# Masked probability copies on another engine, sample attention in pairs, cache requests and late keys reordered

**Profiler page.** How to read it: one execution, slowest core, us unless ns; L and a number is a source line. 1 busy time by engine, 2 the same in 40 slices (tenths; PEclk the granted TensorE clock), 3 DMA queues, 4 the chain that set the end, 5 groups by cost and what they waited for, 6 DMA issues and landing times.

```text
span 2488.3 us, 45073 instructions; the slowest of 8 cores (2468.9 to 2488.3 us)
## 1 busy us (share of the span) xinstructions
PE 2435.5 (98%) x16056; PEld 1349.2 (54%) x16056; DVE 1542.7 (62%) x3440; ACT 658.0 (26%) x2133; POOL 158.7 (6%) x292
## 2 busy tenths in 40 slices
PE   5999999999999999999999999999999999999997
PEld 4644444444456555555444655555544666666643
DVE  0366666666772666666587266666668546666587
ACT  0223223321222323232131133323312223333210
POOL 2000000000000000000000000000000000000100
PEclk9999999999999999999999999999999999999999
DMA  9644544447574544545765855555665755555652
GB/s 145 95 80 72 84 73 82 72 85 204 172 199 86 87 76 85 91 76 87 143 191 157 149 84 94 90 96 92 89 179 180 171 109 100 100 99 98 120 205 106
DMA packets 217084, 286.34 MB, mean 115 GB/s; under 512 B 151408, under 2 KB 169968, under 8 KB 206048
## 3 DMA queue, kind: packets, MB, share of 16 engines
q0 software_dynamic: 56064, 151.41, 37.0%
q1 hardware_dynamic: 160064, 131.86, 20.1%
q10 hardware_dynamic: 736, 0.20, 0.0%
HBM read 357.25 MB, written 45.78 MB: 162 GB/s over the span
## 4 chain that ended last, share of the span: by engine, by line
PE 91%; DMA 4%; DVE 3%; issue 1%; POOL 0%; ACT 0%; DVEq 0%; SPq 0%; ACTq 0%; POOLq 0%
PE ps L562 65%; PE ps L663 18%; PE ps L764 3%; PE ps L614 2%; PE ps L595 2%; DMA sb_scr<-lnb 1%; DMA sb_bufA<-xt 1%; DMA sb_bufA<-wout 1%; PE ps L660 1%; DMA sb_bufB<-wout 1%; DVE sb_bufA L1083 0%; DVE sb_scr L1101 0%; DVE sb_PTm L967 0%; DVE sb_bufA L1091 0%; DVE sb_scr L1122 0%
## 5 line engine op out<-in xcount | busy, mean ns | idle before, releaser
L562 PE MATMUL ps<-sb_bufA,sb_wbuf 128*128 128x400 bf16 (+5 forms) x4640 | 849.7, 344 | 0.0
L562 PE MATMUL ps<-sb_bufB,sb_wbuf 128*128 128x432 bf16 (+8 forms) x4864 | 804.1, 327 | 1.8 <-DVE sb_bufA L1188 1.8
L562 PEld LDWEIGHTS ps<-sb_bufA,sb_wbuf 128*128 128x128 bf16 x4640 | 446.1, 98 | 391.1 <-issue 10.3
L562 PEld LDWEIGHTS ps<-sb_bufB,sb_wbuf 128*128 128x128 bf16 x4864 | 466.9, 98 | 328.9 <-issue 11.5
L807 ACT ACTIVATE sb_Sf<-sb_Sf,sb_negm 128x129 f32<-128x129 f32 x608 | 236.9, 392 | 254.2 <-DVE sb_negm L976 253.4
L1261 POOL DMA_DIRECT2D sb_wbuf<-win x199 | 105.8, 532 | 1986.7 <-PE ps L562 1534.3
L663 PE MATMUL ps<-sb_wres,sb_bufB 128*128 128x512 bf16 x960 | 220.5, 379 | 3.7 <-DVE sb_bufA L1050 3.7
L663 PE MATMUL ps<-sb_wres,sb_bufA 128*128 128x512 bf16 x864 | 199.8, 381 | 2.7 <-DVE sb_bufB L1050 2.7
L913 ACT ACTIVATE sb_scr<-ps 128x432 f32<-128x432 f32 (+6 forms) x192 | 97.8, 510 | 298.2 <-PE ps L562 298.0
L1197 DVE TENSOR_TENSOR sb_scr<-sb_scr,ps 128x480 f32<-128x480 f32 (+7 forms) x96 | 55.8, 581 | 179.3 <-PE ps L562 179.2
L1210 DVE SCALAR_TENSOR_TENSOR sb_scr<-sb_scr,ps 128x432 f32<-128x432 f32 (+6 forms) x96 | 55.6, 580 | 172.4 <-ACT sb_scr L913 172.0
(11 more groups left out here) (182 smaller groups left out, 1940.3 us busy)
## 6 DMA issues: line engine op xcount, KB each, us to landing
sb_wbuf<-win POOLq DMA_DIRECT2D x199, 512.0 KB, 5.6
sb_wres<-wout POOLq DMA_DIRECT2D x48, 512.0 KB, 7.8
xres<-sb_bufA SPq DMA_DIRECT2D x20, 1024.0 KB, 5.1
sb_bufB<-xres SPq DMA_DIRECT2D x18, 1024.0 KB, 5.6
sb_bufA<-xin SPq DMA_DIRECT2D x11, 1024.0 KB, 5.0
xres<-sb_bufB SPq DMA_DIRECT2D x10, 1024.0 KB, 5.3
sb_bufA<-xres SPq DMA_DIRECT2D x9, 1024.0 KB, 6.0
y<-sb_bufB SPq DMA_DIRECT2D x8, 1024.0 KB, 3.9
```

The costliest lines, as they stand in the source:

```text
L562: ins = h.matmul(ps[bank][:, 0:n], lhsT=w[:, kc, :], rhs=hcols(l, kc, s, n), start=(kc == 0), stop=(kc == 15))
```

**Timings so far.**

| what | before |
|---|---|
| time, median of 3 | 2489.43 us (2488.62 to 2499.17) |
| profiled execution, its own time | 2489.82 us |
| span of the slowest core (core 3) | 2488.3 us |
| spans of cores 0 to 7 | 2478.7, 2468.9, 2470.8, 2488.3, 2470.9, 2480.8, 2480.1, 2486.2 us |
| TensorE busy | 2435.5 us (98%) |
| VectorE busy | 1542.7 us (62%) |
| ScalarE busy | 658.0 us (26%) |
| GpSimd busy | 158.7 us (6%) |
| mean granted TensorE clock, core 3 | 0.995 |

**Reference program.**

```python
def combine(x, o_att, o_conv, g_att, g_conv, w_out, ln_g, ln_b):
    mix = jnp.concatenate([o_att * jax.nn.silu(g_att), o_conv * jax.nn.silu(g_conv)], axis=-1)
    out = jnp.einsum('btm,md->btd', mix, w_out)
    return layer_norm(DEEPNORM_ALPHA * x + out, ln_g, ln_b)

for l in range(DEPTH):                                  # DEPTH 4, D_MODEL 2048
    q, k, v, g_a, b_g, u, g_c = split_projection(xp, w_in[l])   # u = c_gate * h_conv
    o_att = prompt_window_attention(q, k, v, sinks[l])  # window 128, 16 heads x 64, 4 KV heads
    cy, c_state = causal_conv(u, conv_w[l], zeros)      # width 3
    xp = combine(xp, o_att, b_g * cy, g_a, g_c, w_out[l], ln_g[l], ln_b[l])
    q, k, v, g_a, b_g, u, g_c = split_projection(xs, w_in[l])
    o_att, k_buf, v_buf = sample_window_attention(q, k, v, cache_k[l], cache_v[l], sinks[l])
    cy, c_state = causal_conv(u, conv_w[l], state_conv[l])
    xs = combine(xs, o_att, b_g * cy, g_a, g_c, w_out[l], ln_g[l], ln_b[l])
# attention: softmax(q.k/8 - slope*dist, with one sink logit per head) . v
# prompts (2, 4096, 2048) with 16 meta tokens ahead; samples (32, 4, 2048), caches of 128 keys
```

**Patch.** The two masked copies (M) of every attention group move from VectorE's stream into GpSimd's, which now walks through ORDER too and requests each weight where TensorE has passed the item that frees its buffer. In layers 0 to 2 the last but one group's PV moves behind the first segment of the output stage and the last group's PV one segment later. The samples' attention works on two samples at once, on 128 partitions, in PSUM banks 3, 5 and 6. GpSimd waits for the late weight before it requests the caches. The first halves' and second halves' V projections of layers 1 to 3 both come ahead of the third piece of K, and staging for the new K and V rows moves into another scratch buffer. VectorE's and ScalarE's parts of the samples' attention change in the same way as TensorE's, shown below. The host's tables of sinks and sample masks are doubled to 128 rows.

```diff
-                bb, odd = divmod(slot - off, 2)
-                if odd == 0 and 0 <= bb < 4:
-                    out.append((kind, bb, 0))
+                pair, rest = divmod(slot - off, 4)
+                if rest == 0 and 0 <= pair < 2:
+                    out.append((kind, pair, 0))
...
-            if i == n - 1 and k == len(mine) - 1:
+            if l == DEPTH - 1 and i == n - 1 and k == len(mine) - 1:
                 order.append(("PV", i - 1) + groups[i - 1])
             if k < len(mine):
                 order.append(mine[k])
     assert not stream
     order += [("UC", 0, 0), ("UC", 1, 0)]
-    return order + output_order(l, [[("M", n - 1) + groups[n - 1]], [("PV", n - 1) + groups[n - 1]]])
+    tail = [[("M", n - 1) + groups[n - 1]], [("PV", n - 1) + groups[n - 1]]]
+    return order + output_order(l, tail if l == DEPTH - 1 else [[("PV", n - 2) + groups[n - 2]]] + tail)
 
 
 def layer_order(l):
...
-        out += [("V", blk, 0) for blk in range(l, NPB - 2)] + [("K", 0, 2), ("K", 1, 2), ("V", NPB - 2, 0)]
+        out += [("V", blk, half) for half in range(2) for blk in range(l, NPB - 2)]
+        out += [("K", 0, 2), ("K", 1, 2), ("V", NPB - 2, 0), ("V", NPB - 2, 1)]
         out += [("K", kc2, p) for kc2 in range(2) for p in range(3, np_k)]
         out += [("V", NPB - 1, 0), ("V", NPB - 1, 1), ("VS", 0, 0), ("VS", 0, 1), ("KT", 0, 0)]
-        out += [("V", blk, 1) for blk in range(l, NPB - 1)]
     out += [("VS", 0, 0), ("VS", 0, 1), ("SC", 0, 0)] if l == 0 else [("SC", 0, 0)]
     return out + mixed_order(l)
...
-        kt_ps = [ps6h[:, r * 256:(r + 1) * 256] for r in range(2)]
-        pt_ps = [ps6h[:, 512 + r * 128:512 + (r + 1) * 128] for r in range(2)]
-        s_ps = [ps[7][0:64, r * 144:(r + 1) * 144] for r in range(2)]
-        pv_ps = ps[7][:, 288:416].rearrange("p (k q) -> p k q", k=2)
+        kt_ps = ps6h[:, 0:512].rearrange("p (s k t) -> p s k t", s=2, k=2)
+        pt_ps = ps6h[:, 512:768]
+        s_ps = ps[3]
+        pv_ps = [ps[5][:, r * 256:(r + 1) * 256].rearrange("p (k q) -> p k q", k=2) for r in range(2)]
...
                     elif kind == "sS":
-                        _, bb, _ = item
-                        sg = 4 * l + bb
-                        r = bb % 2
+                        _, p, _ = item
+                        sg = 2 * l + p
                         e.wait_ge("s_kT", sg + 1)
                         e.wait_ge("qs_done", 16 * (l + 1))
-                        e.wait_ge("gated", GROUP0[l + 1])
-                        e.wait_ge("s_biased", 2 * sg if bb >= 1 else 0)
+                        e.wait_ge("s_biased", 3 * sg)
+                        for s in range(2):
+                            for kc2 in range(2):
+                                h.matmul(s_ps[:, s * 128:(s + 1) * 128],
+                                         lhsT=qs2[:, p, kc2, :, :].rearrange("p s q -> p (s q)"), rhs=old.ksT[:, s, kc2, :],
+                                         start=(kc2 == 0), stop=(kc2 == 1))
                         for kc2 in range(2):
-                            h.matmul(s_ps[r][:, 0:128], lhsT=qs2[:, bb, kc2, :], rhs=old.ksT[r][:, kc2, :],
-                                     start=(kc2 == 0), stop=(kc2 == 1))
-                        for kc2 in range(2):
-                            ins = h.matmul(s_ps[r][:, 128:144], lhsT=qs2[:, bb, kc2, :], rhs=kT[:, kc2, NP:NT],
-                                           start=(kc2 == 0), stop=(kc2 == 1))
+                            ins = h.matmul(s_ps[:, 256:272], lhsT=qs2[:, p, kc2, :, :].rearrange("p s q -> p (s q)"),
+                                           rhs=kT[:, kc2, NP:NT], start=(kc2 == 0), stop=(kc2 == 1))
                         ins.then_inc(sems["s_scores"], 1)
                     elif kind == "sP":
-                        _, bb, _ = item
-                        sg = 4 * l + bb
-                        r = bb % 2
+                        _, p, _ = item
+                        sg = 2 * l + p
                         e.wait_ge("s_pdone", sg + 1)
-                        e.wait_ge("s_pt", 2 * sg if bb >= 1 else 0)
-                        e.wait_ge("s_kT", 4 * l + 4 if bb else sg + 4)
-                        h.transpose(out=pt_ps[r][:, 0:64], in_=old.Sb[r][:, 0:128], identity=identb[0:64, 0:64])
-                        h.transpose(out=pt_ps[r][0:16, 64:128], in_=old.Sb[r][:, 128:144],
-                                    identity=identb[0:64, 0:64]).then_inc(sems["s_ptr"], 1)
+                        e.wait_ge("s_pt", 2 * sg)
+                        h.transpose(out=pt_ps[:, 0:128], in_=old.Sb[p][:, 0:128], identity=identb[:, :])
+                        h.transpose(out=pt_ps[0:16, 128:256], in_=old.Sb[p][:, 128:144],
+                                    identity=identb[:, :]).then_inc(sems["s_ptr"], 1)
                     elif kind == "sV":
-                        _, bb, _ = item
-                        sg = 4 * l + bb
-                        r = bb % 2
+                        _, p, _ = item
+                        sg = 2 * l + p
                         e.wait_ge("s_pt", 2 * (sg + 1))
                         e.wait_ge("sv_dma", 16 * (l + 1))
                         e.wait_ge("v_new", 4 * l + 4)
-                        e.wait_ge("s_gated", 4 * sg)
-                        e.wait_ge("s_biased", 2 * (4 * l + 4))
                         for kc2 in range(2):
-                            h.matmul(pv_ps[:, kc2, :], lhsT=old.sv[:, bb, kc2 * 128:(kc2 + 1) * 128],
-                                     rhs=old.PTs[r], start=True, stop=False)
-                            ins = h.matmul(pv_ps[:, kc2, :], lhsT=vnew[:, kc2 * 128:(kc2 + 1) * 128],
-                                           rhs=old.PT2[r], start=False, stop=True)
+                            for s in range(2):
+                                h.matmul(pv_ps[p][:, kc2, s * 64:(s + 1) * 64], lhsT=old.sv[:, 2 * p + s, kc2 * 128:(kc2 + 1) * 128],
+                                         rhs=old.PTs[p][:, s * 64:(s + 1) * 64], start=(kc2 == 0 and s == 0), stop=False)
+                        for kc2 in range(2):
+                            for s in range(2):
+                                ins = h.matmul(pv_ps[p][:, kc2, s * 64:(s + 1) * 64], lhsT=vnew[:, kc2 * 128:(kc2 + 1) * 128],
+                                               rhs=old.PT2[p][:, s * 64:(s + 1) * 64], start=False, stop=(kc2 == 1 and s == 1))
...
+                        if l > 0:
+                            e.wait_ge("zr_out0", zout(l + 1))
+                            e.wait_ge("zr_out1", zout(l + 1))
+                            e.wait_ge("kv_out", 16 * 2 * (l + 1))
                         h.copy(out=scrA[:, s - 126:s - 126 + m], in_=ps[bank][:, 0:m]).then_inc(sems["ring_act"], 1)
                     elif kind == "UC":
                         h.copy(out=old.ucst[:, c * 512:(c + 1) * 512], in_=ps[bank][0:10, :]).then_inc(sems["ring_act"], 1)
...
                     elif kind == "N":
                         _, i, c, b0, nb = item
                         gs = GROUP0[l] + i
+                        e.wait_ge("pt_dma", 16 * gs)
                         e.wait_ge("exp_done", 2 * gs + 2)
                         h.reciprocal(out=st_rden[:, 0:2 * nb], in_=st_den[:, 0:2 * nb]).then_inc(sems["recip"], 1)
                         e.wait_ge("recip", gs + 1)
...
-                    elif kind == "M":
-                        _, i, c, b0, nb = item
-                        gs = GROUP0[l] + i
-                        e.wait_ge("const_pool", 16 * 2)
-                        e.wait_ge("pt_dma", 16 * (gs + 1))
-                        e.wait_ge("pv_done", gs)
-                        for sc in range(2):
-                            h.tensor_tensor(out=PTm[sc][:, 0:256 * nb].rearrange("p (t q) -> p t q", q=128),
-                                            in0=PT[:, 0:256 * nb].rearrange("p (t q) -> p t q", q=128),
-                                            in1=tri[:, sc:sc + 1, :].broadcast_to([128, 2 * nb, 128]),
-                                            op=ALU.mult).then_inc(sems["pt_sbuf"], 1)
...
-            for m, (l, key, _, _, i) in enumerate(WEIGHTS):
+            def load_weight(m):
+
+                l, key, _, _, i = WEIGHTS[m]
                 if l > 0 and key == ("G", 0):
                     e.wait_ge("pe_z", 4 * first_block(l))
                     h.dma_start(out=wres[:, V1_PLACE[l], :], in_=wind[l * NWIN + V1_ROW]).then_inc(sems["v1_dma"], 16)
...
-                if key == ("W", RING_KC[-1]):
-                    e.wait_ge("pe_group", GR.projected(l))
-                    h.dma_start(out=SPENT[l].wlate, in_=woutd[l * 16 + LATE_KC]).then_inc(sems["wlate_dma"], 16)
-                    h.dma_start(out=SPENT[l].sk, in_=ckd[l].rearrange("b s f -> s b f")).then_inc(sems["sk_dma"], 16)
-                    h.dma_start(out=SPENT[l].sv, in_=cvd[l].rearrange("b s f -> s b f")).then_inc(sems["sv_dma"], 16)
+
+            for m in range(3):
+                load_weight(m)
```

(136 more changed lines are left out.)

38 lines of the change are left out of this document (17 added, 21 removed).

**Estimate beforehand.** TensorE was taken to bound the kernel. A loss of 15 to 24 us on each core at the layer ends, against about 7 us won, with less loss if the late weight is quicker, gave 2496 us, range 2472 to 2518.

**Outcome.** Slower: a run takes 1.8% more time than it did.

The kernel became slower: 1.0181 of the time before, 95% interval 1.0154 to 1.0208, where 2496 us (1.003) was forecast with a range up to 2518 us.

A forecast was written before the change was run, and what follows sets the result against it.

The forecast's parts named there:

- What bounds the kernel, and that relief for VectorE is worth nothing: Whole kernel: TensorE bounds it, busy 2435.5 of 2488.3 us; moving masked copies off VectorE, busy 62%, was counted as nothing.
- The stall at each layer's end: Last group's masked copies on GpSimd come late: 6 to 9 us lost in the last layer, 3 to 5 in each other.
- 8 us (less traffic beside it): Estimated landing time of the late weight at each layer's end, against about 11.8 us in the last layer before.
- less loss if the late weight is quicker: Layer ends: the 15 to 24 us loss on each core would shrink with a quicker late weight; no size given.
- Mid-layer, GpSimd's copies have the time of several projections, though they may hold VectorE up: Middle of each layer: GpSimd's masked copies have enough time but may hold VectorE up; no loss was counted.
- About 7 us to be won: Output-stage waits of 3.7 + 2.7 us mostly removed by later cache requests, plus about 2 us from pairing samples.
- The strongest way to the other side: Late weight lands in 5 us, copies under 3 us, about 2474 us; faster by over 0.5% was given 0.23.

**Why the prediction was wrong.**

The forecast was 2496 us, practically no change; the kernel became 1.8% slower (ratio 1.0181, 1.0154 to 1.0208), about 2537 us. **The main cause is an order in GpSimd's stream: the last attention group's masked copies stand behind its wait for the late weight, and TensorE stands still until they are made, 8.2, 8.3, 8.3 and 10.7 us at the ends of the four layers.** With that one wait taken away the kernel took 1.0016 of the time before (0.9964 to 1.0068), by medians on one chip 2493.7 us against 2489.1 us. With only these four of 88 groups copied on GpSimd, and all others on VectorE, it took 1.0116 (1.0087 to 1.0144).

- *What bounds the kernel, and that relief for VectorE is worth nothing.* Right that TensorE bounds it: 98% busy before, 96% after. (The waits for the first load of x were 24.4 of its 52.8 us of idle time before, not "most" of them.) But VectorE was not relieved either. Its busy time rose from 1542.7 to 1567.2 us, since beside GpSimd's copies normalising took 70.1 us more (1876 ns each, and 1080 before), the masks of the convolution's input 21.3 us more and its steps 10.4 us more, which with smaller changes outweighs the 100.3 us of copies that had gone.
- *The stall at each layer's end.* The mechanism, the place and the order of the sum were right; its size was not, and this is the step that failed. It was put at 6 to 9 us in the last layer and 3 to 5 us in each other, 15 to 24 us in all, and measured 35.6 us. The copies were inside their estimate (4.20 us for 128x1024 twice, 3.24 us for 128x768 twice, against 2.5 to 5). The mis-sized term is the late weight: "8 us (less traffic beside it)" was assumed, and it landed after 12.1 us in layer 0 and 10.1 us in the last, against 13.3 and 11.7 us before. Taking the two cache requests from beside it saved 0.4 to 1.6 us in the four layers, not 4. With the measured landing the same sum gives layer 0: 0.5 us from the first output matmul to the request, 12.1 landing, 1.5 for two cache requests, 3.2 copying, less 9.9 us until TensorE asks: 7.4 us, against 8.2 measured.
- *The forecast drawn from the sum.* A loss of 15 to 24 us less 7 us won puts the kernel 8 to 17 us above 2489.4 us, at 2497 to 2506 us. The forecast of 2496 us lies under its own sum, with only "less loss if the late weight is quicker" to carry it.
- *What a stall costs beyond itself.* Left out. After the 8.2 us stop the granted clock was 0.50 for 5 us, and 12 matmuls took 5.28 us and not 2.75; the mean clock of the slowest core fell from 0.995 to 0.984. The output matmuls with weights in sb_wres took 11.7 us more in all (388 and 387 ns each against 379 and 381), and with GpSimd's wait taken away 379 ns again.
- *"Mid-layer, GpSimd's copies have the time of several projections, though they may hold VectorE up", with nothing in the sum.* The copies were indeed rarely late for TensorE (2.4 of 38.0 us), but the second half of the sentence had a price. With the mid-layer copies alone on GpSimd and the last group's on VectorE the kernel took 1.0045 (1.0028 to 1.0062), with 15.3 us of waits for PSUM banks that VectorE frees. Such waits for VectorE's gate product were 1.8 us before, 16.2 us in the kernel after, and 1.2 us with all copies back on VectorE.
- *About 7 us to be won.* The 3.7 + 2.7 us of waits for VectorE's additions did go, as said. The pairs of samples were worth more TensorE time than the 2 us forecast: 1.02 us for a pair against 2.34 us for two single samples, 2.6 us in each layer, about 10 us by the chain of waits. But asking for the caches only after the late weight has landed has a price that was left out. With all copies back on VectorE and the rest of the change kept, the median was 2487.6 us against 2489.1 us before, and TensorE waited 5.6 to 8.9 us on each core for the caches. The kernel after shows no such waits; its stalls give the caches time to land.
- *The strongest way to the other side*, a late weight in 5 us and copies under 3 us for a time near 2474 us, needed a landing that no layer came near.

On the profiled slowest core the terms come near the whole: 35.6 us of stalls, 11.7 us of slower output matmuls and 14.4 us more of waits for banks, less 6.4 us of waits won and about 10 us for the pairs, is some 45 us of the 47.6 us by which it grew. The two losses also add up on one chip: 1.0116 with the last groups' copies alone on GpSimd, 1.0045 with the rest alone, 1.0170 with both.

That VectorE is held up by a port is read from the lengths and not tested by itself. A mask of 128x370 took 4.72 us where it took 0.44 us at most before, and ended 0.2 us after the two GpSimd copies that it ran beside (4.21 us); a convolution step took 5.50 us in place of 1.28. The Trainium skill, page "SBUF — State Buffer", section "SBUF: two separate sides", says that a GpSimd instruction and a VectorE instruction that works in a two-port mode or reads two SBUF inputs take one shared port pair in turn, and each holds it for a whole instruction. By that rule the trace agrees: the instructions that stretched (normalising, the convolution step, the mask) are of those kinds, and the scoring step with one input in PSUM stayed at 377 to 379 ns. In two points the record goes past the rule: the mask and the convolution step outlasted two GpSimd copies and not one, and each is recorded as started 0.2 to 0.3 us ahead of the first of them.

What stays open: why the late weight takes 10 to 12 us even without the caches beside it. The first block of x (1024 KB) and another weight are requested within 1.2 us of it, and no run moved them. Open too is what else, besides the waits for the caches, makes the kernel slower when the wait for the late weight is kept behind the copies.

**What to carry to other kernels.**

When work moves to a queue that also waits for transfers, list all that stands ahead of it in that queue at its tightest deadline, and take each transfer's duration from the very place in the trace: an optimistic 8 us for a landing that the rows showed at 11.8 was nearly the whole error of the sum's largest term. Then look at what runs beside the moved work on the engine it left; here that engine ended with more busy time than before, though a fifteenth of its work had gone. The compute with a deadline belongs ahead of the wait: that took the waits for copies from 38.0 to 2.4 us. But ask what the wait itself is for. Kept behind the copies it left the kernel at 2508.7 us, with the caches 5.5 to 7.5 us late on every core; taken away it left 2493.7 us, against 2489.1 us before.

**What the runs showed of the hardware.**

- GpSimd multiplied 128x1024 bf16 by a mask in 2.1 us and 128x768 in 1.6 us (4.20 and 3.24 us for two), at 128x1024 3.3 times VectorE's time (1.29 us for two). The Trainium skill, page "GPSIMD Engine Reference", section "Elementwise — side-by-side cycle accounting", has GpSimd's two-input add at 4497 ns for 2048 fp32 elements, about half the speed of VectorE. The measured 2.1 us for 1024 lies near half of that figure, and the larger ratio here goes with VectorE's 0.65 us for one bf16 copy.
- One 4.2 us pair of GpSimd copies could stretch a VectorE instruction that alone takes 1.28 us to 5.50 us: it outlasted both copies, not one.
- Twelve matmuls after an 8.2 us stop ran at a granted clock of 0.50 and took 5.28 us in place of 2.75, so a stall of TensorE costs more than its length.
